# Hybrid encoder layer on eight cores: where the query and key products stand between u and the state-space work

## The diff under test

The query chunks get the numbers directly behind u, ahead of keys and values, and the queue loads the fourth query chunk ahead of the key chunk. TensorE takes the query products behind u, then one half of the keys, the turns of the queries, block inputs 0, the other half of the keys, block inputs 1, values, block inputs 2, and all four chunks of the first gates, then block output 0. VectorE makes the own tokens' normed input `xo` ahead of u's tiles, takes the second half of the keys behind scan 0, and makes a block's state products W behind the scan of the next block. The queries' copies live in the buffer that the lag blocks and `c_pair` use later, so GpSimd builds those after the queries' turns. ScalarE's order follows.

```diff
 C_U = 2 * (FH + KD)
-C_K = C_U + 2
+C_Q = C_U + 2
+C_K = C_Q + 4
 C_V = C_K + 1
-C_Q = C_V + 1
-C_GATE = C_Q + 4
+C_GATE = C_V + 1
 C_GLU = C_GATE + 8
...
 OPENED = {S_HI: C_K, S_HI + 1: C_V, S_X: C_V, S_KEYS: C_GLU,
-          **{n: C_U - 4 for n in range(S_ADDED, S_HI)}, **{n: C_Q + 7 for n in range(S_MORE, S_SCAN)},
-          **{n: C_Q + 9 for n in range(S_SCAN, S_KEYS)}}
+          **{n: C_U - 4 for n in range(S_ADDED, S_HI)}, **{n: C_GATE + 3 for n in range(S_MORE, S_SCAN)},
+          **{n: C_GATE + 5 for n in range(S_SCAN, S_KEYS)}}
+def in_parts(c):
+    return c < C_Q or C_K <= c <= C_V
+def part_of(c):
+    return c - 4 if c >= C_K else c
...
     for c in range(C_END):
-        n = min(range(SLOTS if c < C_Q else N_SLOTS), key=lambda n: free[n])
+        n = min(range(SLOTS if in_parts(c) else N_SLOTS), key=lambda n: free[n])
         assert free[n] < c
...
         ev = over_x(2, 512)
-        qT = over_x(2, QG, OWN)
         gsig = over_x(2 * KD, OWN)
...
             w1b.append(sb("w1b", [P, 2, GB, P], stack=s2)[:])
-            k_even = sb("k_even", [P, LAGS, 4, CH], stack=s2)
+            q_area = sb("q_area", [P, LAGS * 4 * CH + 9 * GB // 2 * CH], stack=s2)
+            ev_q = q_area[:, 0:2 * 512].rearrange("p (b n) -> p b n", b=2)
+            k_even = q_area[:, 0:LAGS * 4 * CH].rearrange("p (l q c) -> p l q c", l=LAGS, q=4)
+            c_pair = q_area[:, LAGS * 4 * CH:].rearrange("p (n j q c) -> p n j q c", n=3, j=GB // 2, q=3)
             uo = sb("uo", [P, KS, CHUNK, OCH], stack=s2)
-            c_pair = sb("c_pair", [P, 3, GB // 2, 3, CH], stack=s2)
             eb = sb("eb", [P, 2, 2, GB, PCH], stack=s2)
...
-                n, k = (c - C_Q) // 4, (c - C_Q) % 4
+                n, k = ((c - C_GATE) // 4 + 1, (c - C_GATE) % 4) if c >= C_GATE else (0, c - C_Q)
                 weight_chunk(c, [cols_of(c, 0, D, win, 2 * k, 2, (COL_Q, COL_GS, COL_GA)[n])])
...
                         own_weights(c)
+            own_weights(C_Q + ADDED)
             weight_chunk(C_K, [cols_of(C_K, 0, 2 * P, win, 0, KD, COL_K)])
             weight_chunk(C_V, [cols_of(C_V, 0, KVH * DH, win, 0, KD, COL_V)])
-            for c in range(C_Q + ADDED, C_GLU):
+            for c in range(C_GATE, C_GLU):
                 own_weights(c)
...
             step(pool.tensor_tensor(group_pick[:], own_group[:, 0:4, 0], own_group[:, 4:8, 0], ALU.add))
-            step(pool.memset(c_pair[:], 0.0))
-            lag_blocks(0)
-            pair_c(0)
             pool.wait_ge(u_ready, KS)
...
             input_kernel_in(2)
-            pool.wait_ge(chunk_done, C_V + 1)
-            lag_blocks(1)
+            pool.wait_ge(tr_mm, B_Q + 2)
+            step(pool.memset(c_pair, 0.0))
+            lag_blocks(0)
+            pair_c(0)
             input_kernel_in(3)
...
             spread_decay(2)
-            pair_c(1)
+            pool.wait_ge(chunk_done, C_V + 1)
+            lag_blocks(1)
             phases_in(3)
             spread_decay(3)
+            pair_c(1)
             lag_blocks(2)
...
             def chunk_ready(c):
-                if c < C_Q:
-                    pe.wait_ge(w_hi, c + 2)
-                    pe.wait_ge(w_lo, c + 2)
+                if in_parts(c):
+                    pe.wait_ge(w_hi, part_of(c) + 2)
+                    pe.wait_ge(w_lo, part_of(c) + 2)
                 else:
...
                         pe.wait_ge(norms[1]["rstd_ready"], 1)
-            chunk_ready(C_K)
-            for a in (0, 1):
-                pe.wait_ge(u_ready, a + 1)
-                stand(2 * a, C_K, a, KD, xh, xl, every=2).then_inc(chunk_done if a else k_mm, 1)
             nv = KVH * DH
...
                 if n == 0:
-                    pe.wait_ge(v_ready, 1)
-                if n == 1:
-                    pe.wait_ge(q_ready, 1)
+                    pe.wait_ge(u_ready, 3)
                 turn(B_Q + n)
...
-                c, b = C_Q + 4 * n + k, B_Q + 2 * n
+                c, b = C_GATE + 4 * (n - 1) + k if n else C_Q + k, B_Q + 2 * n
                 chunk_ready(c)
                 if k == 0 and n == 1:
-                    pe.wait_ge(ev_ready, B_Q + 2)
+                    pe.wait_ge(k_ready, 2)
                 if k == 0 and n == 2:
...
                     pe.wait_ge(uo_ready, 1)
-                    pe.wait_ge(q_ready, 2)
+                    pe.wait_ge(v_ready, 1)
                 pe.wait_ge(c_paired, i + 1)
...
+            def keys(a):
+                stand(2 * a, C_K, a, KD, xh, xl, every=2).then_inc(chunk_done if a else k_mm, 1)
+            pe.wait_ge(xo_ready, 1)
+            pe.wait_ge(u_ready, 2)
+            for k in range(4):
+                own_chunk(0, k)
+            chunk_ready(C_K)
+            keys(0)
+            turn_own(0)
+            turn_own(1)
             pe.wait_ge(u_ready, KS)
...
             ssm_input(0)
+            keys(1)
+            ssm_input(1)
             chunk_ready(C_V)
-            pe.wait_ge(k_ready, 2)
+            pe.wait_ge(q_ready, 2)
             pe.wait_ge(xk_ready, 1)
...
             ins.then_inc(chunk_done, 1)
-            pe.wait_ge(xo_ready, 1)
-            ssm_input(1)
+            ssm_input(2)
             for k in range(4):
-                own_chunk(0, k)
-            ssm_input(2)
-            turn_own(0)
-            own_chunk(1, 0)
-            turn_own(1)
-            own_chunk(1, 1)
+                own_chunk(1, k)
             ssm_output(0)
             ssm_input(3)
-            own_chunk(1, 2)
-            own_chunk(1, 3)
-            ssm_output(1)
             turn_own(2)
             turn_own(3)
+            ssm_output(1)
             scores(0)
...
             regroup_out(2)
+            split_hi(C_V)
             regroup_out(3)
-            split_hi(C_V)
+            all_kept(act)
+            act.wait_ge(xo_ready, 1)
+            evacuate(B_Q)
+            evacuate(B_Q + 1)
             regroup_in(1)
-            all_kept(act)
...
                 act.wait_ge(tr_mm, a + 1)
-                act.activation(qT[:, a].rearrange("p r n -> p (r n)"), PS[:, 4, TR_COL[a]:TR_COL[a] + QG * OWN], ACT.Copy,
+                act.activation(qT[:, a].rearrange("p r n -> p (r n)"), PS[:, TR_BANK[a], 0:QG * OWN], ACT.Copy,
                                scale=DH ** -0.5).then_inc(q_ready, 1)
...
+            queries(0)
+            queries(1)
             state_inputs(0)
+            state_inputs(1)
             values_out()
-            state_inputs(1)
-            evacuate(B_Q)
-            evacuate(B_Q + 1)
-            queries(0)
             state_inputs(2)
-            queries(1)
-            state_inputs(3)
             evacuate(B_GATE)
             evacuate(B_GATE + 1)
+            state_inputs(3)
             gates_out(0)
...
             def split_lo(c):
-                ve.wait_ge(w_hi, c + 2)
+                ve.wait_ge(w_hi, part_of(c) + 2)
                 ve.tensor_tensor(left(c)[:, 0:words(c)], raw(c)[:, 0:words(c)], as_f32(hi(c)[:, 0:words(c)]), ALU.subtract
...
+            tt(xo[:], h_own[:], rstd_b[:, 0:OWN].unsqueeze(1).to_broadcast([P, KD, OWN]), ALU.mult)
+            ve.tensor_tensor(xo[:], xo[:], gains[:, 1, :].unsqueeze(2).to_broadcast([P, KD, OWN]), ALU.mult
+                             ).then_inc(xo_ready, 1)
             ve.wait_ge(u_mm, 1)
...
-            tt(xo[:], h_own[:], rstd_b[:, 0:OWN].unsqueeze(1).to_broadcast([P, KD, OWN]), ALU.mult)
-            ve.tensor_tensor(xo[:], xo[:], gains[:, 1, :].unsqueeze(2).to_broadcast([P, KD, OWN]), ALU.mult
-                             ).then_inc(xo_ready, 1)
-            for a in (0, 1):
+            def key_half(a):
                 if a:
...
                                  ).then_inc(k_ready, 1)
+            key_half(0)
...
                 link(ins)
-                after(ve, y_mm, i - 1)
                 for part, src in ((F, slice(0, OCH)), (B, slice(None, None, -1))):
...
                 ins.then_inc(sx_ready, 1)
+            def states_ahead(i):
+                par = i % 2
                 ve.wait_ge(sx_ready, i + 1)
...
-            for i in range(KS):
+            scan(0)
+            key_half(1)
+            for i in range(1, KS):
                 scan(i)
+                states_ahead(i - 1)
+            states_ahead(KS - 1)
...
```

More of the change, by code:

```diff
@@ L109 @@
 ACC_BANK = [2, 3, 2, 3, 2, 3, 3, 1, 2, 3, 0, 1, 2] + [0, 1, 2, 3] * 2 + [0, 2, 1] + [0, 3]
-TR_BANK = [4, 4, 2, 3, 2, 3, 5, 6, 7, 6, 7, 4, 5] + [4, 5, 6, 7] * 2 + [4, 6, 5] + [6, 7]
+TR_BANK = [4, 5, 2, 3, 2, 3, 5, 6, 7, 6, 7, 4, 5] + [4, 5, 6, 7] * 2 + [4, 6, 5] + [6, 7]
 BLOCK_END = ([C_Q + 3] * 2 + [C_GATE + 3] * 2 + [C_GATE + 7] * 2 + [C_GLU] + [C_BA + 3] * 2 + [C_BS, C_BS + 1]
@@ L113 @@
 LAGS = 2 * CHUNK - 1
-TR_COL = [0, 256, 0, 0, 0, 0, 256, 256, 256, 0, 0, 0, 0] + [0] * UP2 + [0, 0]
+TR_COL = [0, 0, 0, 0, 0, 0, 256, 256, 256, 0, 0, 0, 0] + [0] * UP2 + [0, 0]
 def gate_block(p):
@@ L290, in build @@
         lag0 = raw_row[:, 4 * P:5 * P]
+        qT = raw_row[:, P:5 * P].rearrange("p (a r n) -> p a r n", a=2, r=QG)
```

(12 more changed lines are left out.)

## The computation

```python
proj = h @ w_in                                   # 1024 -> 4608
q, k, v, u, g_s, g_a = jnp.split(proj, SPLITS, axis=-1)
y_attn = windowed_gqa(q, k, v, sink)              # 16 heads of 64, 4 key heads, window 128
y_ssm = ssm_branch(u, ...)                        # bidirectional diagonal scan, GELU, GLU
merged = sigmoid(g_s) * (y_ssm @ w_branch_ssm) + sigmoid(g_a) * (y_attn @ w_branch_attn)
return merged @ w_out
```

## Where the time went without the edit

| | |
|---|---|
| three timed runs, us | 674.97, 682.69, 716.12 (median 682.69) |
| profiled execution, us | 671.36 |
| its span, slowest core, us | 669.6 (cores 662.8 to 669.6) |
| PE busy | 617.9 us, 92% |
| PE weight loads busy | 541.3 us, 81% |
| VectorE busy | 389.6 us, 58% |
| ScalarE busy | 177.8 us, 27% |
| GpSimd busy | 120.1 us, 18% |
| moved by DMA | 115.30 MB, 172 GB/s over the span |

### Its profile

The page is one execution under the profiler, slowest core; times in us unless marked ns, Lnnn a source line. Parts: engine busy times, 40 slices in busy tenths (PEclk is TensorE's granted clock), DMA queues, the critical chain, the costliest instruction groups (busy, mean ns, idle before and its releaser), DMA issues.

```text
span 669.6 us, 13211 instructions; the slowest of 8 cores (662.8 to 669.6 us)
## 1 busy us (share of the span) xinstructions
PE 617.9 (92%) x5781; PEld 541.3 (81%) x5781; DVE 389.6 (58%) x595; ACT 177.8 (27%) x253; POOL 120.1 (18%) x255
## 2 busy tenths in 40 slices
PE   3799997999999999999999999999997887999965
PEld 3698997999999999999999999999965654344512
DVE  3753526875778556876669865454297994122201
ACT  3534312233221323132231314321232145110000
POOL 3686991300020002000000000022023300000000
PEclk9999998999999999999999999999998987999999
DMA  8616422423334625344232331957799999999992
GB/s 225 159 1 153 120 64 64 119 83 107 87 103 143 183 75 136 100 124 129 65 87 79 88 88 49 277 176 230 207 305 329 331 328 329 328 330 335 334 333 86
DMA packets 106713, 115.30 MB, mean 172 GB/s; under 512 B 15232, under 2 KB 87168, under 8 KB 105888
## 3 DMA queue, kind: packets, MB, share of 16 engines
q1 hardware_dynamic: 92560, 100.15, 49.0%
q0 software_dynamic: 3040, 12.06, 5.6%
q10 hardware_dynamic: 11056, 2.25, 2.1%
HBM read 107.60 MB, written 6.85 MB: 171 GB/s over the span
## 4 chain that ended last, share of the span: by engine, by line
PE 66%; issue 13%; DVE 7%; POOL 6%; DMA 4%; ACT 2%; ACTq 1%; POOLq 0%; DVEq 0%; SPq 0%
PE PS L811 52%; PE PS L831 5%; DMA mask<-in_ssm_mask 3%; POOL prm L577 2%; PE PS L1062 1%; PE PS L1031 1%; POOL prm L586 1%; DMA x_nat<-in_tokens 1%; PE PS L886 1%; PE PS L821 1%; DVE kern L1847 1%; PE PS L901 1%; DVE xl L1571 1%; PE PS L1077 1%; POOL prm L588 1%
## 5 line engine op out<-in xcount | busy, mean ns | idle before, releaser
L811 PE MATMUL PS<-xh,wh 128*128 128x264 f32 x800 | 165.1, 287 | 4.6 <-DVE xl L1571 2.0
L811 PE MATMUL PS<-xh,ring_lo 128*128 128x264 f32 x800 | 163.9, 286 | 1.0 <-issue 1.0
L811 PE MATMUL PS<-xl,wh 128*128 128x264 f32 x800 | 163.6, 286 | 0.0
L811 PEld LDWEIGHTS PS<-xh,wh 128*128 128x128 f32 x800 | 125.0, 189 | 7.7 <-issue 4.1
L811 PEld LDWEIGHTS PS<-xh,ring_lo 128*128 128x128 f32 x800 | 124.7, 190 | 0.0
L811 PEld LDWEIGHTS PS<-xl,wh 128*128 128x128 f32 x800 | 124.5, 189 | 0.0
L1557 DVE TENSOR_TENSOR ring_lo<-ring,wh 128x2048 fp32r<-128x2048 f32 (+1 forms) x41 | 83.5, 2037 | 32.8 <-ACT wh L1287 32.6
L1287 ACT ACTIVATE wh<-ring 128x2048 fp32r<-128x2048 f32 (+1 forms) x41 | 69.6, 1697 | 58.1 <-PE PS L811 45.8
L811 PE MATMUL PS<-gh,wh 128*128 128x264 f32 x352 | 71.9, 286 | 1.3 <-issue 1.3
L811 PE MATMUL PS<-gl,wh 128*128 128x264 f32 x352 | 71.8, 286 | 0.0
L811 PE MATMUL PS<-gh,ring_lo 128*128 128x264 f32 x352 | 71.3, 284 | 0.0
(11 more groups left out here) (306 smaller groups left out, 809.6 us busy)
## 6 DMA issues: line engine op xcount, KB each, us to landing
ring<-in_ffn_w_gate SPq DMA_DIRECT2D x22, 512.0 KB, 12.1
ring<-in_ffn_w_up SPq DMA_DIRECT2D x22, 512.0 KB
ring<-in_w_in SPq DMA_DIRECT2D x8, 1024.0 KB
ring<-in_ffn_w_down SPq DMA_DIRECT2D x16, 384.0 KB
ring<-in_ffn_w_down SPq DMA_DIRECT2D x16, 320.0 KB
added<-in_w_in SPq DMA_DIRECT2D x4, 1024.0 KB
more<-in_ffn_w_gate SPq DMA_DIRECT2D x4, 1024.0 KB
ring<-in_ffn_w_down SPq DMA_DIRECT2D x4, 1024.0 KB
```

The source lines that it names most:

```text
L811: ins = pe.matmul(PS[:, bank + a, 0:HALF], w[:, cols], xt[:, k, a * HALF:(a + 1) * HALF], start=k == 0 and n == 0, stop=k == nk - 1 and n ...
```

## On the chip

Slower: a run takes 0.6% more time than it did.

The changed kernel is slightly slower: 680.07 us against 676.38 us (medians of 20 runs each), ratio 1.006 with a 95% interval of 1.0042 to 1.0078. 0.6% of 676.38 us is 4.1 us.

A forecast was written before the change was run, and what follows sets the result against it. The weights' DMA transfers set the end: 5.0 us of gaps closed, less 1 us, gives 4 us, from the profiled 671.4 us to 667.4 us. As the timed median lies higher, it said 670 us, range 662 to 680 us.

The forecast's parts named there:

- The end is set by the weights, so the sum is one of idle DMA time.: From 485 us the DMA share is about 1.0; reordering TensorE is worth only what lets the weights start earlier.
- Releasing the gates early closes both gaps before 500 us.: At 465 to 470 and 475 to 480 us, 5.0 us without traffic, filled by chunks whose slots open earlier.
- Values end about 10 us later, and 1 us is to be taken back for it.: Queries and block inputs go ahead of the values; chunks held by their slots come later, deducting 1 us.
- The slot behind the last block output opens 1 to 2 us earlier.: Next gate, issued at 539.56 us before; removing a VectorE wait brings it 1 to 2 us earlier, not in addition.
- The state products behind the next scan.: Work moved behind the next scan removes a VectorE wait before the last block output's slot: 1 to 2 us, not additional.
- The rival that was named, a queue starved near 495 us and again near 540 us.: Last block's state products wait for the output product before; values and slots late, end about 687 us; slower by over 2%: 0.04.

## Looking back

### Why the prediction was wrong

The forecast was 670 us, with a gain of 4 us from the change; the changed kernel took 680.07 us, 1.006 of the kernel before, so it lost about as much as it was to gain. (670 us with a gain of 4 us supposes 674 us for the kernel before, which took 676.38 us: 2.4 of the 10.1 us between forecast and result are that.) **The main cause is a collision on the DMA engines.** The gate chunks that the early query products release run beside the regrouping of u, which is written to DRAM and read back on ScalarE's queue. On core 0 of the changed kernel the last write lands 8.6 us after its issue, and issuing the 8 reads of the second half holds ScalarE for 13.02 us. With the 8 reads issued by the weight queue ahead of those chunks, which wait until then, and nothing of TensorE's or VectorE's order changed, write and reads take 3.2 and 3.79 us, and the kernel takes 675.39 us against 675.85 us of before: ratio 1.0003 (0.9977 to 1.003) instead of 1.006.

- *The end is set by the weights, so the sum is one of idle DMA time.* Borne out in the main. Idle time from 465 to 560 us rose from 5.2 to 8.3 us as a mean of the cores, 3.1 us of the 4.1 us lost.
- *Releasing the gates early closes both gaps before 500 us.* Nearly right in size: 5.1 us idle became 1.0 us.
- *Values end about 10 us later, and 1 us is to be taken back for it.* This step failed. TensorE's new order alone does make them about 10 us later (10.9 us with the collision taken out), and that costs nothing. But they came 19.2 us later (505.9 against 486.7 us), because TensorE had to wait for ScalarE's copy of block input 0. The sum counted the weight chunks as the only traffic in the gaps and left out the regroup, whose transfers and whose issue by ScalarE stand ahead of that copy. In place of 1 us, 7.2 us were lost from 500 to 560 us, most of it (5.4 us) before 530 us, where the weight queue stood and waited for the values.
- *The slot behind the last block output opens 1 to 2 us earlier.* Wrong, and not through the collision alone: it opened 9.9 us later (copy 0 was 11.2 us later), with the collision taken out 2.5 us later, and with only the state products moved, on the kernel before, 4.0 us later (medians of the cores in one execution each). The last two cost nothing that shows, because the weight queue still had transfers in hand. With copy 0 alone held back by 9.8 us in the kernel before, the slot came 5.7 us later, 0.3 us of DMA time were idle behind 500 us, and the ratio was 1.0025 (0.9991 to 1.0059). In the changed kernel, with the queue run dry at 500 to 515 us on the slowest core, and the slot at 551 us, that reserve did not cover it. So neither the late values of the new order nor a late copy empties the queue by itself; the two together do.
- *The state products behind the next scan.* Not the cause: moved alone, in the kernel before, they gave 0.9983 (0.9942 to 1.0024), and with them undone the changed kernel still took 1.0082 (1.0051 to 1.0113).
- *The rival that was named, a queue starved near 495 us and again near 540 us.* The queue did starve, at 500 to 515 us and, on core 0, at 535 to 545 us (DMA share 0.62 and 0.52), but not for the reason given, the state products that wait for an output product; and its 687 us was 7 us too high.

Two half measures show that both sides of the collision count. Holding the gates until the reads had landed freed ScalarE but left the DMA engines idle for 9.5 us from 465 to 500 us, 1.008 (1.003 to 1.013). Letting ScalarE copy first and issue the reads afterwards left the write late on half of the cores; on the others the last of the reads landed only 18 to 19.5 us after its issue, and the block input that needs it waited. The last output's slot was late on all (546.8 us), and the ratio was 1.0112 (1.0041 to 1.0184).

On core 7 of the changed kernel the 264 KB write took 15.24 us beside the gate chunks; with the chunks held back it took 3.2 us on core 0. The Trainium skill, in "DMA: Bandwidth & Descriptors", section "Issuing engines are not separate DMA queues", says that transfers run on the same 16 engines and interleave, whichever engine started them. The trace agrees with that. The same section calls the sequencer's time to start a transfer usually small relative to the transfer. For one read that holds here too, 1.4 us of issue as a mean against a median of 11.7 us to landing; but eight issues in a row held ScalarE for 11.34 us, and for 3.8 us on core 0 with the gates held, at a DMA share of 0.54, so for a row of starts the measurement decides.

What stays open is why the repaired order, with 1.3 us less DMA idle time than before (3.9 against 5.2 us from 465 to 560 us), shows no gain: 1.3 us are 0.2%, less than the interval resolves. Open too is the part of each loss that idle time does not cover: 1.0 us of 4.1 us in the changed kernel.

### What to carry to other kernels

Where a transfer queue stands on buffers and its gaps are to be filled, list first what else moves in those gaps: here small transfers of another queue on a latency path lost more from sharing than the bulk gained. A compute engine that issues transfers in the middle of its program pays their congestion in its own time. What worked here was to issue them from the queue that causes the congestion, ahead of the bulk, and to hold the bulk only until they were issued (1.0003) and not until they had landed (1.008). And for an end set by transfers, compare kernels by idle DMA time in each stretch. From 465 to 560 us it told 3.1 of the 4.1 us lost in the changed kernel, 3.8 of 5.5 us with the state products back, 4.4 of 5.4 us with the gates held, but only 3.2 of 7.6 us where ScalarE copied first (in four runs): the direction wherever the loss was clear, the size in part. The busy times of the four engines, under 3 us apart in the two kernels, told neither.

### What the runs showed of the hardware

The time to issue eight reads of 66 KB from ScalarE was 3.8 to 6.7 us in the kernel before and 8.8 to 14.8 us in the changed kernel, and in that time ScalarE ran nothing else. The DMA share was 0.67 while core 0 of the kernel before issued them in 5.13 us, and 0.99 while core 7 of the changed kernel issued them in 11.34 us. On core 7 of the changed kernel TensorE's granted clock read 0.63 and then 0.50 (1.2 GHz of 2.4) in the stretches from 490 to 500 us, after its idle time from about 487 us; the next block input took 3.79 us in place of 2.04 us for the same 64 products. A late copy on ScalarE thus cost TensorE more than the wait.
